# RWKV-7 recurrence: one tile's state chain beside the next tile's scores and inverse, group norm beside the scores

## The chip, the cores and the metric

The kernel runs on one core of one Trainium2 chip. The metric is the device time of one execution in microseconds (us), lower being better; it is given as the median of several runs.

## The reference

A two-part model on 1024 tokens with 1024 channels. The part that changes is the time mixing of the RWKV-7 layer: 16 heads of 64 channels, each with a 64 by 64 state `S` that goes through the tokens in order.

```
S_t = S_{t-1} diag(w_t) + (S_{t-1} a_t) b_t^T + v_t k_t^T ;  y_t = S_t r_t        (a = -kk, b = kk * a)
kk  = normalised(k * k_k) per head ;  k = k * (1 + (a - 1) * k_a) ;  decay = exp(-exp(w))
y   = layer_norm per head(y) * g + b ;  y = y + sum(r * k * r_k) * v ;  out = (y * g) @ w_o
```

Before it come the first block and the projections of r, w, k, v, a and g, after it the output product, an MLP, an attention layer and another MLP. None of them changes.

## The kernel before

The recurrence (class `Recurrence`) goes over 8 tiles of 128 tokens, each of two chunks of 64 tokens (c = 0 and 1). A tile t takes five kinds of work, and each is a generator that yields after a step, with one version for each engine:

- **elementwise(t)**: SyncE (SP) loads w, k, a, r and v of the tile from a scratch tensor (512 KB each; `load`, L1952 to L1958). VectorE (DVE) makes the running sum of the log decay (`tensor_tensor_scan`, L2018) and `kk` (L2019), ScalarE (ACT) squares `kk` (L2084) and takes exponentials (L2086, L2093, L2094) and a square root (L2089), TensorE (PE) sums norms (L1984), spreads them (L1996) and sums the bonus (L2006), DVE writes `ar`, `bk`, the decays `dec`, and the bonus times v (L2074).
- **scores(t)**, 14 steps: PE multiplies `bk` by `ar` for each chunk in four products (L2112), transposes `bk` (L2120) and v (L2128). DVE masks the scores into `m` (L2143), ACT copies their part for the inverse (L2161), the transposed `bk` (L2168) and v (L2177).
- **inverse(t)**: a triangular inverse for both chunks by doubling, 6 levels. Each level is a mask on GpSimd (POOL, L2277), products on PE (L2192), a copy on ACT (L2267) and two additions on DVE (L2245, L2246); the first uses L2230 and L2234, the last writes `inv` with L2253. After each part it calls `pump`, which lets other streams take a step.
- **chain(t)**: for each chunk four links, in order: *rhs* on PE (L2316 and L2319: state times `ar`, plus `m` times v) with its copy on ACT (L2350); *u*, the inverse times rhs (L2326), with its copy; *update*, `bt` times `vu` (L2336), which DVE adds to the state and scales (L2381, L2384); *y* (L2341) with its copy into `y_tok`. The next chunk's rhs needs the state and that copy.
- **finish(t)**, the group norm: DVE sums (L2412) and centres (L2419), ACT squares (L2449), DVE sums again (L2423), ACT takes the root (L2452), DVE scales (L2430), PE transposes in two halves (L2402), ACT scales and shifts them in 8 pieces (L2461), DVE adds the bonus (L2436) and multiplies by g (L2440).

Every engine works through its own queue strictly in the order in which `run` (L2470) writes it. Before, each tile has two stages. In the first, inverse(t) runs with elementwise(t+1) and finish(t-1) pumped in between. In the second, the eight links of chain(t) run with two steps of scores(t+1) after each link. Products of scores and inverse take four PSUM banks in turn (`main`); norms, bonus, update and transposed y take two (`side`); rhs and u share one bank and y has another, in both kernels.

SP's load of tile t+1 waits, among others, for `bonus` and for the transpose of v of tile t (L1954, L1955), and DVE's first elementwise step waits for the last of the five loads, that of v (L2017).

Of the kernel before, what the change touches and what calls it, by code (L numbers as in the profile page):

```python
# [12 lines left out]
P = 128  # L13
T = 1024
D = 1024
KT = D // P
# [5 lines left out]
C = 64  # L22
# [1863 lines left out]
class Recurrence(Phase):  # L1886


    def __init__(self, k, proj):
# [14 lines left out]
        self.m = [take(2 * T) for _ in range(3)]  # L1904
# [7 lines left out]
        self.inv, self.rhs, self.y_tok = take(T), take(T), take(T)  # L1912
        self.dec = [k.small[:, i * 2 * KT:(i + 1) * 2 * KT] for i in range(2)]
# [8 lines left out]
        self.loaded, self.g_loaded = Sig(k, "wkv_in", 16), Sig(k, "wkv_g_in", 16)  # L1922
# [22 lines left out]
    def sync(self, sp):  # L1945
# [64 lines left out]
    def elementwise_ve(self, ve, t):  # L2010
# [6 lines left out]
        ve.wait_ge(*self.loaded(("v", t)))  # L2017
# [31 lines left out]
        if t >= 2:  # L2049
            ve.wait_ge(*self.state_done(t - 2, 1))  # L2050
        ve.do.tensor_copy(self.dec[t % 2], chunks(ec_)[:, :, C - 1]).then_inc(*ew.mark(("dec", t)))
# [19 lines left out]
        y_here = self.y_t[:, :, t * P:(t + 1) * P]  # L2071
        for h in range(2):
# [29 lines left out]
    def scores_pe(self, pe, t):  # L2102
# [20 lines left out]
        for h in range(2):  # L2123
            bank = main.take(("v_turned", t, h))
            pe.wait_ge(*self.loaded(("v", t)))
# [6 lines left out]
    def scores_ve(self, ve, t):  # L2132
        k = self.k
        for c in range(2):
            n = self.chunk(t, c)
            m4 = self.m[n % 3].rearrange("p (j s n) -> p s j n", s=2, n=P)
            if n >= 3:
                ve.wait_ge(*k.mm(("y", *divmod(n - 3, 2))))
# [12 lines left out]
    def scores_ac(self, ac, t):  # L2151
        k = self.k
        for c in range(2):
# [10 lines left out]
            if n >= 3:  # L2164
                ac.wait_ge(*k.mm(("y", *divmod(n - 3, 2))))
# [133 lines left out]
    def chain_pe(self, pe, t):  # L2299
# [3 lines left out]
        for c in range(2):  # L2303
            n, rows = self.chunk(t, c), self.both[c]
            m, bt, vu = self.m[n % 3], self.bt[n % 3], self.vu[n % 3]
# [65 lines left out]
    def chain_ve(self, ve, t):  # L2371
        k, v = self.k, self.chain_v
        decay = self.dec[t % 2].rearrange("p (j c) -> p j c", c=2)
# [96 lines left out]
    def run(self, eng, elementwise, scores, inverse, chain, finish):  # L2470
        def pump_of(*streams):
            def pump():
                for s in streams:
                    next(s, None)
# [940 lines left out]
```

## Time and profile before

| | |
|---|---|
| median of 3 runs | 4249.62 us (4243.39 to 4252.41) |
| the profiled execution: its own time | 4247.5 us |
| its span, first to last instruction | 4245.7 us |
| PE busy, share of the span | 86% |
| DVE / ACT / POOL busy | 40% / 35% / 27% |
| mean granted TensorE clock | 0.91 of full speed |

A granted clock of 1.00 is 2.4 GHz, 0.50 is 1.2 GHz, and a value between is a mixture within the stretch. Times in the trace are counted from the first instruction. An engine's idle time is put down to whatever released the instruction that ended it.

### The profile page before, as it was taken

To read this page: it belongs to the slowest core of one execution; us is meant where nothing else is said; L and a number is where in the kernel's file an instruction comes from. 1 tells how busy PE (TensorE), PEld (TensorE's weight loads), DVE (VectorE), ACT (ScalarE), POOL (GpSimd) and SP (SyncE) were. 2 spreads that over 40 slices of the span, in tenths; PEclk is the share of its full clock that TensorE was granted. 3 is DMA by queue.
4 is the path that set the end of the run, shared out by engine and by line. 5 is a ranking of instruction groups with operands and counts; after the bars stand their busy time and mean duration, and the time that the engine had idled before them with its cause. 6 is when DMAs were issued, how large, how long until landed. Compare 5 with 4: busy or idle time off the path is not lost.

```text
span 4245.7 us, 58934 instructions
## 1 busy us (share of the span) xinstructions
PE 3640.4 (86%) x25664; PEld 3019.2 (71%) x25664; DVE 1691.1 (40%) x2531; ACT 1483.4 (35%) x2412; POOL 1158.2 (27%) x647
## 2 busy tenths in 40 slices
PE   6994489999958788778899999899866798999997
PEld 5873478776747777766788888678566676888885
DVE  2015434553356676646211113520177653111125
ACT  4113434454424333433311212331377533122122
POOL 3210024343311221233322223332133333221222
PEclk9996589899978889989999999899788898999998
DMA  3110022434510100122211112222100221111112
GB/s 125 60 40 8 0 99 80 139 115 138 151 63 32 62 32 32 37 100 70 65 50 50 45 50 65 94 93 82 67 30 31 75 80 64 50 50 50 45 60 85
DMA packets 129297, 282.90 MB, mean 67 GB/s; under 512 B 10864, under 2 KB 60272, under 8 KB 128912
## 3 DMA queue, kind: packets, MB, share of 16 engines
q1 hardware_dynamic: 129040, 279.13, 19.8%
q8 instruction: 203, 3.33, 0.3%
q14 instruction: 54, 0.44, 0.0%
HBM read 232.43 MB, written 46.66 MB: 66 GB/s over the span
## 4 chain that ended last, share of the span: by engine, by line
PE 73%; DVE 15%; ACT 6%; issue 2%; DMA 2%; POOL 1%; SPq 0%; DVEq 0%; ACTq 0%
PE psum L480 56%; PE psum L2192 4%; DVE arena_float L3175 2%; DMA arena_float<-scratch_v 2%; PE psum L2112 1%; PE psum L2316 1%; PE psum L3050 1%; PE psum L3029 1%; DVE tmp L2716 1%; PE psum L1984 1%; ACT x_t L703 1%; PE psum L538 1%; PE psum L2006 1%; DVE rena_float L523 1%; DVE x_t L666 1%
## 5 line engine op out<-in xcount | busy, mean ns | idle before, releaser
L480 PE MATMUL psum<-arena_float32r,arena_float32r 128*128 128x512 f32 x11328 | 2632.6, 394 | 108.4 <-POOL arena_float32r L419 46.1
L480 PEld LDWEIGHTS psum<-arena_float32r,arena_float32r 128*128 128x128 f32 x11328 | 2149.7, 190 | 582.6 <-POOL arena_float32r L419 50.3
L419 POOL TENSOR_TENSOR arena_float32r<-rena_float,arena_float32r 128x1024 fp32r<-128x1024 f32 x340 | 824.6, 2429 | 1674.7 <-ACT arena_float32r L412 1674.5
L412 ACT CAST arena_float32r<-rena_float 128x1024 fp32r<-128x1024 f32 x340 | 354.9, 1047 | 587.9 <-DMA rena_float<-in_w_down 298.4
L2716 DVE TENSOR_TENSOR tmp<-tmp 128x512 f32<-128x512 f32 x128 | 103.7, 842 | 507.6 <-ACT tmp L2703 507.6
L2192 PE MATMUL psum<-rena_float,rena_float 64*64 64x64 f32 x7168 | 247.5, 230 | 59.9 <-DVE rena_float L2246 40.8
L2192 PEld LDWEIGHTS psum<-rena_float,rena_float 64*64 64x64 f32 x7168 | 237.8, 146 | 76.1 <-issue 53.8
L2277 POOL TENSOR_TENSOR rena_float<-rena_float,const 128x512 f32<-128x512 f32 x96 | 142.3, 1490 | 503.6 <-ACT rena_float L2161 236.0
L2703 ACT ACTIVATE tmp<-psum 128x512 f32<-128x512 f32 x128 | 71.4, 597 | 465.4 <-PE psum L480 465.4
L2764 DVE TENSOR_TENSOR x_t<-x_t,psum 128x1024 f32<-128x1024 f32 (+1 forms) x64 | 61.1, 954 | 380.1 <-PE psum L480 380.1
L1595 DVE SCALAR_TENSOR_TENSOR rena_float<-x_t,vec,rena_float 128x511 f32<-128x511 f32 (+1 forms) x96 | 98.1, 1037 | 92.8 <-ACT rena_float L1588 92.8
L3125 ACT ACTIVATE arena_float<-arena_float,small 128x256 f32<-128x256 f32 (+7 forms) x128 | 98.5, 771 | 69.8 <-DVE small L3180 69.0
L2267 ACT COPY rena_float<-psum 128x512 f32<-128x512 f32 x80 | 46.3, 589 | 186.6 <-PE psum L2192 186.2
L3050 PE MATMUL psum<-arena_float32r,arena_float32r 128*128 128x512 f32 (+3 forms) x384 | 98.8, 396 | 11.7 <-POOL arena_float32r L3244 10.3
L2708 ACT CAST arena_float32r<-tmp 128x512 fp32r<-128x512 f32 x128 | 78.7, 624 | 56.7 <-DVE tmp L2716 56.7
L3175 DVE CUSTOM_DVE_ANT_0 arena_float<-psum,arena_float 128x256 f32<-128x256 f32 (+7 forms) x128 | 92.6, 755 | 14.7 <-PE psum L3050 11.0
L3061 PE MATMUL psum<-const,arena_float 128*128 128x128 f32 x288 | 49.9, 308 | 54.4 <-ACT arena_float L3133 32.2
L3243 POOL TENSOR_TENSOR arena_float32r<-x_t,arena_float32r 64x256 fp32r<-64x256 f32 x64 | 47.5, 743 | 174.4 <-ACT arena_float32r L3112 172.0
L2720 DVE TENSOR_TENSOR arena_float32r<-tmp,arena_float32r 128x512 fp32r<-128x512 f32 x128 | 84.3, 690 | 26.3 <-ACT arena_float32r L2708 22.0
L1984 PE MATMUL psum<-const,arena_float 128*128 128x2 f32 x128 | 28.6, 353 | 72.6 <-ACT arena_float L2084 72.6
L3050 PEld LDWEIGHTS psum<-arena_float32r,arena_float32r 128*128 128x128 f32 x384 | 71.1, 218 | 22.0 <-issue 11.4
L3061 PEld LDWEIGHTS psum<-const,arena_float 128*128 128x128 f32 x288 | 36.4, 158 | 70.2 <-issue 25.5
(309 smaller groups left out, 3584.8 us busy)
## 6 DMA issues: line engine op xcount, KB each, us to landing
rena_float<-in_w_up SPq DMA_DIRECT2D x80, 512.0 KB, 3.4
rena_float<-in_w_down SPq DMA_DIRECT2D x80, 512.0 KB, 3.4
rena_float<-in_w_in SPq DMA_DIRECT2D x32, 512.0 KB, 3.5
rena_float<-in_w_kv SPq DMA_DIRECT2D x24, 512.0 KB, 3.5
x_t<-in_x_t SPq DMA_DIRECT2D x32, 256.0 KB, 6.5
rena_float<-in_w_out SPq DMA_DIRECT2D x16, 512.0 KB, 3.5
rena_float<-in_w_ple_gate SPq DMA_DIRECT2D x16, 512.0 KB, 3.4
rena_float<-in_w_r SPq DMA_DIRECT2D x16, 512.0 KB, 4.2
```

The source lines that it names most:

```text
L412: ac.do.copy(self.split(i)[0], self.whole(i)).then_inc(*self.high.mark(i))
L419: po.do.tensor_tensor(low, self.whole(i), high, ALU.subtract).then_inc(*self.low.mark(i))
L480: done = pe.do.matmul(out[:, half(h if self.h is None else n % 2)], part[:, kk, cols], x[:, kk, half(h)], start=first, stop=kk == self.kt ...
L1595: ve.do.scalar_tensor_tensor(out=dst[:, first:], in0=k.x_t[:, j, h * HALF + first - 1:last - 1], scalar=k.col("a_mu_2", self.MIX[m] * KT + ...
L2192: done = pe.do.matmul(bank[rows, j * C:(j + 1) * C], lhs_t[rows, j, :], rhs[rows, j, :], start=True, stop=True, skip_group_check=True)
L2277: po.do.tensor_tensor(tiles(self.q_c[c], C), tiles(self.l_c[c], C), repeat(k.cst("levels", C, at=i * C), KT), ALU.mult).then_inc(*self.inv ...
L2716: ve.do.tensor_tensor(k.tmp[:, half(h)], k.tmp[:, half(h)], k.tmp[:, half(h)], ALU.mult).then_inc(*mlp.on_vector.mark(("square", g, n, h)))
L2720: ve.do.tensor_tensor(mlp.hidden[1][:, n, half(h)], k.tmp[:, half(h)], mlp.hidden[0][:, n, half(h)], ALU.subtract).then_inc(*k.low_v.mark( ...
L3050: done = pe.do.matmul(unit[:, c0:min(c0 + HALF, n)], q[:, s, w, at], self.proj.k_parts[:, 2 * h + s, c0:min(c0 + HALF, n)], start=w == 1, ...
L3061: done = pe.do.transpose(unit[:, j * P:(j + 1) * P], row[:, j * P:(j + 1) * P], k.ident)
L3125: ac.do.activation(row, row, ACT.Exp, bias=st[:, 2 + s:3 + s], accum_out=st[:, 4 + s:5 + s]).then_inc(*self.on_scalar.mark(("exp", h, b, s)))
L3175: ve.do.tensor_tensor_reduce(out=rows[s][:, 0:n], in0=self.score.view((h, b, s))[:, 0:n], in1=bias[:, T - n:T], scale=1.0, scalar=-3e38, o ...
```

## The change

The order in `run` is new. A tile again has two stages, but the links of the chain are spread over both:

- **score stage of t**: the 14 steps of scores(t+1), with a step of finish(t-1) after each even step, and the four links of chunk 0 of chain(t) after steps 0, 3, 6 and 9 on PE, and one step later on the other engines (`behind`).
- **inverse stage of t+1**: inverse(t+1) with elementwise(t+2) pumped in between, and the four links of chunk 1 of chain(t) at pump steps 1, 4, 7 and 9 on PE, and one later on the others.

Tile 0 has no finish beside it, the last tile's inverse stage has no elementwise, and the last tile's chain runs at the end with finish(6) beside it, followed by finish(7).

Further: `m` has four buffers in place of three and `dec` three in place of two; `y_tok` lies in `k.tmp`. v has a signal and a load of its own (`load_v`), which alone waits for the bonus and the transpose. The other four loads wait for the last use of their buffers in elementwise only, and run two tiles ahead. DVE's first step waits for the load of r, and only the bonus product and the transpose wait for v.

```diff
         def load(t):
             if t:
-                for of in (self.ew(("bk_k", t - 1)), self.side.done(("bonus", t - 1, 1)), self.ew(("dec", t - 1)), self.ew(("ar_r", t - 1)),
-                           k.mm(("v_turned", "wkv", t - 1, 1)), self.ea(("e2", t - 1))):
+                for of in (self.ew(("bk_k", t - 1)), self.ew(("rk0", t - 1)), self.ew(("dec", t - 1)), self.ew(("ar_r", t - 1)),
+                           self.ea(("e2", t - 1))):
                     sp.wait_ge(*of)
-            for name, dst in (("w", self.w_), ("k", self.k_), ("a", self.a_), ("r", self.r_), ("v", self.v_)):
+            for name, dst in (("w", self.w_), ("k", self.k_), ("a", self.a_), ("r", self.r_)):
                 sp.do.dma_start(dst, flat(name, t)).then_inc(*self.loaded.mark((name, t)))
+
+        def load_v(t):
+            if t:
+                sp.wait_ge(*self.side.done(("bonus", t - 1, 1)))
+                sp.wait_ge(*k.mm(("v_turned", "wkv", t - 1, 1)))
+            sp.do.dma_start(self.v_, flat("v", t)).then_inc(*self.v_loaded.mark(t))
...
         load(0)
+        load_v(0)
+        load(1)
+        load_v(1)
         for t in range(TT):
-            if t + 1 < TT:
-                load(t + 1)
             if t:
                 load_g(t - 1)
+            if t + 2 < TT:
+                load(t + 2)
+                load_v(t + 2)
         load_g(TT - 1)
...
+    FIRST, SECOND = (0, 3, 6, 9), (1, 4, 7, 9)
+
+    def run(self, eng, behind, elementwise, scores, inverse, chain, finish):
...
+        def beside_inverse(t, links):
+            nxt, step = elementwise(eng, t + 1) if t + 1 < TT else iter(()), itertools.count()
+
+            def pump():
+                next(nxt, None)
+                if next(step) - behind in self.SECOND:
+                    next(links, None)
+
+            inverse(eng, t, pump)
+            drain(nxt, links)
+
         drain(elementwise(eng, 0), scores(eng, 0))
-        for t in range(TT):
-            nxt = elementwise(eng, t + 1) if t + 1 < TT else iter(())
-            last = finish(eng, t - 1) if t else iter(())
-            inverse(eng, t, pump_of(nxt, last))
-            drain(nxt, last)
-            links, nxt = chain(eng, t), scores(eng, t + 1) if t + 1 < TT else iter(())
-            for _ in links:
-                next(nxt, None)
-                next(nxt, None)
-            drain(nxt)
-        drain(finish(eng, TT - 1))
+        beside_inverse(0, iter(()))
+        for t in range(TT - 1):
+            links, out = chain(eng, t), finish(eng, t - 1) if t else iter(())
+            for step, _ in enumerate(scores(eng, t + 1)):
+                if step % 2 == 0:
+                    next(out, None)
+                if step - behind in self.FIRST:
+                    next(links)
+            drain(out)
+            beside_inverse(t + 1, links)
+        out = finish(eng, TT - 2)
+        for _ in chain(eng, TT - 1):
+            next(out, None)
+        drain(out, finish(eng, TT - 1))
```

## Rows read from the trace of the kernel before

**Rows 1.** Busy time by stretch: both stages of a tile, two slow stretches.
```profile
core 0: us, PE busy (x) PEld busy (x) DVE busy (x) ACT busy (x) POOL busy (x), PEclk, DMA share, GB/s
...
1519.70:1542.40 22.70, 22.36 (x478) 20.59 (x473) 13.23 (x25) 12.22 (x25) 2.71 (x2) 1.00 0.01 3
1542.40:1599.00 56.60, 42.86 (x1030) 40.05 (x1028) 40.78 (x54) 18.65 (x31) 14.10 (x10) 0.85 0.16 58
...
1552.00:1562.00 10.00, 6.17 (x66) 6.15 (x68) 6.61 (x7) 7.19 (x10) 0.00 (x0) 0.56 0.01 2
...
1578.00:1584.00 6.00, 5.66 (x108) 5.70 (x110) 5.97 (x7) 0.59 (x1) 1.29 (x1) 0.51 0.01 3
```

**Rows 2.** Chain that ended last in the recurrence: start us, us, what.
```profile
1357.22 1.87 PE psum L2316 x64
...
1543.36 7.90 DMA arena_float<-scratch_v
1551.28 2.29 DVE arena_float L2018
1559.41 5.71 PE psum L2192 x128
...
1762.14 1.87 PE psum L2316 x64
...
1820.46 1.87 PE psum L2316 x64
```

**Rows 3.** Who waited for whom, 1307.7 to 1712.1 (five tiles): total us, times, longest.
```profile
PE psum L1984 <- ACT arena_float L2084: 33.8, 5, 7.4
...
PE psum L2192 <- DVE rena_float L2246: 29.8, 14, 3.3
```

**Rows 4.** Groups by line, DVE then ACT, same five tiles: busy us, mean ns, idle before.
```profile
L2143 DVE TENSOR_TENSOR ena_float<-psum,const 128x512 f32<-128x512 f32 x40 | 25.8, 686 | 33.1 <-PE psum L2112 32.9
L2384 DVE TENSOR_TENSOR rena_float<-rena_float,small 64x256 f32<-64x256 f32 x40 | 19.4, 484 | 1.4
...
L2381 DVE TENSOR_TENSOR rena_float<-rena_float,psum 64x256 f32<-64x256 f32 x40 | 16.7, 417 | 12.9 <-PE psum L2336 12.0
...
L2440 DVE TENSOR_TENSOR x_t<-rena_float,arena_float 128x1024 f32<-128x1024 f32 x5 | 6.1, 1211 | 0.0
...
L2350 ACT COPY ena_float<-psum 64x512 f32<-64x512 f32 x40 | 23.2, 581 | 31.8 <-PE psum L2319 28.9 <-PE psum L2341 2.3
L2461 ACT ACTIVATE rena_float<-psum,vec 128x128 f32<-128x128 f32 x40 | 15.1, 460 | 19.5 <-PE psum L2402 19.5
L2161 ACT COPY rena_float<-psum 64x256 f32<-64x256 f32 x40 | 14.6, 366 | 19.0 <-DVE ena_float L2143 19.0
...
L2089 ACT ACT_TABLE_LOAD x5 | 6.4, 1283 | 0.1
...
L2449 ACT ACTIVATE rena_float<-rena_float 128x1024 f32<-128x1024 f32 x5 | 5.2, 1042 | 0.0
```

**Rows 5.** Timeline of one tile: start us, us, engine line [idle before <-releaser].
```profile
1519.68 2.06 PE L2316 MATMUL psum<-rena_float,ena_float 64*64 64x64 f32 x64
...
1522.75 1.71 PE L2112 MATMUL psum<-rena_float,ena_float 64*128 64x128 f32 x16
...
1539.25 1.15 PE L2336 MATMUL psum<-rena_float,rena_float 128*64 128x64 f32 x32 [0.34 <-ACT rena_float L2350]
...
1543.59 1.29 DVE L2230 TENSOR_TENSOR rena_float<-rena_float,const 128x512 f32<-128x512 f32 x2
...
1575.24 2.29 DVE L2436 TENSOR_TENSOR rena_float<-rena_float,x_t 128x1024 f32<-128x1024 f32 x1
```

**Rows 6.** Timeline at both ends of the recurrence.
```profile
1230.66 2.29 DVE L2018 TENSOR_TENSOR_SCAN arena_float<-reset,arena_float 128x1024 f32<-128x1024 f32 x1 [7.51 <-DMA arena_float<-scratch_v]
...
1832.15 3.68 PE L2316 MATMUL psum<-rena_float,ena_float 64*64 64x64 f32 x64 [1.33 <-DVE rena_float L2384]
...
1857.07 1.23 DVE L2436 TENSOR_TENSOR rena_float<-rena_float,x_t 128x1024 f32<-128x1024 f32 x1 [4.16 <-ACT rena_float L2461]
```

More of the change, by code:

```diff
@@ L1 @@
+import itertools
 import math
@@ L1903, in __init__ @@
         self.bk = take(2 * T)
-        self.m = [take(2 * T) for _ in range(3)]
+        self.m = [take(2 * T) for _ in range(4)]
         self.bt = [take(T) for _ in range(3)]
@@ L1911, in __init__ @@
         self.q_c = [take(HALF) for _ in range(2)]
-        self.inv, self.rhs, self.y_tok = take(T), take(T), take(T)
-        self.dec = [k.small[:, i * 2 * KT:(i + 1) * 2 * KT] for i in range(2)]
+        self.inv, self.rhs, self.y_tok = take(T), take(T), k.tmp
+        self.dec = [k.small[:, i * 2 * KT:(i + 1) * 2 * KT] for i in range(3)]
         self.norms, self.mean, self.var = k.stats[:, 16:32], k.stats[:, 32:48], k.stats[:, 48:64]
@@ L2016, in elementwise_ve @@
         yield
-        ve.wait_ge(*self.loaded(("v", t)))
+        ve.wait_ge(*self.loaded(("r", t)))
         ve.do.tensor_tensor_scan(ec_, k.reset, w_, 0.0, ALU.mult, ALU.add).then_inc(*ew.mark(("sum", t)))
@@ L2048, in elementwise_ve @@
         ve.do.tensor_tensor(ar4[:, :, 1, :], chunks(r_), chunks(ec_), ALU.mult).then_inc(*ew.mark(("ar_r", t)))
-        if t >= 2:
-            ve.wait_ge(*self.state_done(t - 2, 1))
-        ve.do.tensor_copy(self.dec[t % 2], chunks(ec_)[:, :, C - 1]).then_inc(*ew.mark(("dec", t)))
+        if t >= 3:
+            ve.wait_ge(*self.state_done(t - 3, 1))
+        ve.do.tensor_copy(self.dec[t % 3], chunks(ec_)[:, :, C - 1]).then_inc(*ew.mark(("dec", t)))
         yield
@@ L2071, in elementwise_ve @@
         y_here = self.y_t[:, :, t * P:(t + 1) * P]
+        ve.wait_ge(*self.v_loaded(t))
         for h in range(2):
@@ L2124, in scores_pe @@
             bank = main.take(("v_turned", t, h))
-            pe.wait_ge(*self.loaded(("v", t)))
+            pe.wait_ge(*self.v_loaded(t))
             pe.wait_ge(*main.free(("v_turned", t, h)))
@@ L2135, in scores_ve @@
             n = self.chunk(t, c)
-            m4 = self.m[n % 3].rearrange("p (j s n) -> p s j n", s=2, n=P)
-            if n >= 3:
-                ve.wait_ge(*k.mm(("y", *divmod(n - 3, 2))))
+            m4 = self.m[n % 4].rearrange("p (j s n) -> p s j n", s=2, n=P)
+            if n >= 4:
+                ve.wait_ge(*k.mm(("y", *divmod(n - 4, 2))))
             for h in range(2):
@@ L2164, in scores_ac @@
             if n >= 3:
-                ac.wait_ge(*k.mm(("y", *divmod(n - 3, 2))))
+                ac.wait_ge(*k.mm(("update", *divmod(n - 3, 2), 1)))
             for h in range(2):
@@ L2304, in chain_pe @@
             n, rows = self.chunk(t, c), self.both[c]
-            m, bt, vu = self.m[n % 3], self.bt[n % 3], self.vu[n % 3]
+            m, bt, vu = self.m[n % 4], self.bt[n % 3], self.vu[n % 3]
             if n:
@@ L2372, in chain_ve @@
         k, v = self.k, self.chain_v
-        decay = self.dec[t % 2].rearrange("p (j c) -> p j c", c=2)
+        decay = self.dec[t % 3].rearrange("p (j c) -> p j c", c=2)
         for c in range(2):
@@ L2466, in finish_ac @@
         yield
[L2470 to L2474, printed above, removed]
-            return pump
+    FIRST, SECOND = (0, 3, 6, 9), (1, 4, 7, 9)
+    def run(self, eng, behind, elementwise, scores, inverse, chain, finish):
         def drain(*streams):
@@ L2510, in scalar @@
         ac.wait_ge(*self.proj.over())
[L2511 removed]
+        self.run(ac, 1, self.elementwise_ac, self.scores_ac, self.inverse_ac, self.chain_ac, self.finish_ac)
         yield
@@ L2517, in gpsimd @@
             po.do.memset(self.vu[i][0:C, :], 0.0).then_inc(*self.zeroed.mark(i))
-        self.run(po, self.nothing, self.nothing, self.inverse_po, self.nothing, self.nothing)
+        self.run(po, 1, self.nothing, self.nothing, self.inverse_po, self.nothing, self.nothing)
         yield
```

7 lines of the change are left out of this document (3 added, 4 removed).

## The prediction

> **What bounds the kernel now.** I read the busy table first. PE is busy for most of the span, so the place of the change has to be looked at by itself. The chain of waits gives the recurrence's period: from the first chain product of tile 1 to that of tile 6 are (1762.14 - 1357.22) / 5 = 81.0 us a tile [rows 2]. The stretches then split one tile: the chain stage (1519.7 to 1542.4) is 22.7 us long with PE busy for 22.4, so PE sets it; the inverse stage is 56.6 us long with PE busy for 42.9, so it has 13.7 us of PE idle, and PE's clock is 0.85 of full in it [rows 1]. The change can earn only from that stage.
>
> Who waits for whom says what the idle time is. In five tiles PE waits 33.8 us (6.8 a tile) in front of the norm products for ACT's square, and 29.8 us (6.0 a tile) for DVE's additions in the inverse [rows 3]. The first wait goes back to the DMA of v, which ends when DVE starts its scan at 1551.28 [rows 2]. The clock follows the idle: it is at 0.56 from 1552 to 1562, behind the long gap, and at 0.51 from 1578 to 1584, behind a gap in which PE waited for DVE [rows 1]. PE's work there would otherwise take about half, so these stretches hold about 3 us each.
>
> So a tile is bound by PE in one stage and by queue order, DVE and the lower clock in the other.
>
> **The change part by part.** Nothing is removed from PE or DVE; work changes place. I follow one steady tile through both new stages, with 0 at the stage's first PE instruction (1519.68 before) [rows 5].
>
> *Loads not tied to v.* Four loads now start after rk0, by my estimate over 15 us before their use, against 7.9 us of transfer [rows 2]; they cost and wait for nothing. If that cover went, the old wait would come back. v goes out after the transpose of the tile before, a whole inverse stage before its use. Behind SP's new wait for that transpose stand only the load of g, used a stage later, and the next tile's loads. In the first tile the whole idle time of 7.5 us before the scan goes [rows 6]: -7.5 us, once.
>
> *Score stage: the longest path.* It runs through ACT's and DVE's queues. First score product, rhs and second score product take 0.8 + 3.1 + 0.8 on PE (rhs from 1519.68 to the first score product at 1522.75; 16 score instructions, two steps, take 1.71) [rows 5]. DVE's mask (0.69) and ACT's copy (0.37) of that second step stand before the two rhs copies (2 x 0.58) in ACT's queue [rows 4], so u starts at 7.0 and ends at 8.1. ACT now has, before the u copies, two score copies, the group norm's square (1.04), one transposed copy (0.6) and then the root [rows 4]. The root waits for DVE's second sum, which is done by about 10.4 (centred at 7.5, square, sum), but it is also the place of a new table load: exponentials ran last, so the sqrt table comes in alone (1.28), where before one load served both roots. Root at 11.0, u copies to 12.2, update to 13.3 (1.1 [rows 5]). DVE masks the next step first (0.8 on PE, 0.7 on DVE): 14.9. Then come the eight state operations, four of 0.42 and four of 0.48 [rows 4]: 18.6. Only then DVE masks the step that ACT needs (0.7), and ACT works off its queue: copy 0.37, four pieces of the group norm (4 x 0.46 [rows 4], 1.5 by my estimate since they overlap), copy 0.37, transposed copy 0.6, four more pieces 1.5: 23.6. DVE's last two group-norm passes (1.23 where POOL is idle [rows 6], and 1.21 [rows 4]) end at 26.1, and the inverse's first DVE operation starts there. Before, it started at 1543.59 - 1519.68 = 23.9 [rows 5]. So this stage costs 2.2 us, although a whole chunk of the chain left it. The wait added for update in ACT's bt copies is long satisfied, and the fourth `m` and third `dec` cost nothing.
>
> *Inverse stage up to the first level's z product.* DVE does four operations of 0.65 and is at the scan at 28.7, where before it was there at 31.6. From scan to z are 8.1 us before (1551.28 to 1559.41) [rows 2]. The group norm's square (1.04) leaves ACT's queue there and the load of the exponential table (1.28) takes its place, so I keep 8.1. z starts at 36.8 against 39.7: -2.9. The rhs product of chunk 1 (3.1) lies in PE's gap ahead of the square.
>
> *From z to the end.* PE gains u, update and y (3 x 1.1) and loses the transposed y (an estimated 0.65 for each half, from its eight transposes beside the 16 score instructions): +2.0, inside 6.0 of waiting for DVE [rows 3]. DVE gains eight state operations (3.65) and loses three passes, one of 2.29 [rows 5] and two of about 1.2 (L2440 [rows 4] and its like): -1.0 on the side that PE waits for. The pass of 2.29 stands just in the gap before the second slow stretch [rows 1, 5]; if the clock stays up in half of the tiles that gives another -1.4. I take -2.4. Bounds: 0, if the state operations in front of the third level make the same gap; and -6.8, all 6.0 less the 2.0 that PE gains, and the whole 2.8 of the slow stretch.
>
> A steady tile: -2.9 - 2.4 = -5.3, or 75.7 us.
>
> *Ends.* Tile 0 has no group norm beside its scores: square, table load, root and eight pieces leave the path (1.0 + 1.3 + an estimated 0.2 + 3.0, less what PE then sets): -5. The last inverse stage has no elementwise and PE has few gaps in it; the score stage's +2.2 and chain products of 6.4 (3.1 + 3 x 1.1), less the transposed y (1.3) and an estimated 4.3 of gaps that they fill: +3, between 0 and +7. In the last chain, ACT's root waits behind DVE's state operations, so the y copy that the second chunk needs comes about 3 later, and two DVE passes of 1.2 stand in front of finish(7): +5.4, between 0 and +7.
>
> Sum: 6 x (-5.3) - 7.5 - 5 + 3 + 5.4 = -35.9. Against the profiled execution (4247.5, span 4245.7 and 1.8 around it, 2 below the median of three) that is 4212.
>
> The table load shows in the trace as 1.28 [rows 4], and the next activation follows it. The Trainium skill speaks against the new order here: "ScalarE: Activation LUTs", section "Rules for kernel authors", says to group functions by table set and to finish one set before switching, and its section "What ACT_TABLE_LOAD costs" gives about 2.66 us a switch, drain included. By that figure both new switches of a tile would cost 1.4 us more each, an estimate of 17 us over six tiles, and the sum would be 4229. That is inside the forecast's own range below, so it is no rival by itself.
>
> **The rivals.**
> *A, PE-bound.* Chain and scores fill all gaps, and the clock stays up. PE is busy 65.2 us a tile, of which about 5.5 are the halved clock [rows 1]; with 8 us of handoffs left a tile takes 68, that is -13: 6 x (-13) - 7.5 - 5 + 8.4 gives 4165. For it: the waits have different causes and independent work now stands in them. Against it: the DVE and ACT path above, which no filling shortens.
> *B, slower: the lower clock spreads to the score stage.* That stage ran at 1.00 because PE was busy 98% of it [rows 1]; now PE has gaps of 1 to 2.5 us. The bare last chain, with gaps of 1.3 us, shows what follows: its second rhs took 3.68 for a part that takes 2.06 [rows 5, 6]. With rhs +2, three shorter products of each chunk +0.8, and the scores on the path +0.8, a tile pays 7.6 more: +2.3, and 6 x 2.3 - 4.1 is +10: 4257. It decides from about 6 us a tile.
> *C, nothing measurable.* The score stage runs over by 7 to 8 and not 2.2, because mask, state operations and group norm alternate worse than I laid them; the period stays near 80 to 81: 4241 to 4252. For it: DVE's and ACT's queues are strictly in order.
>
> **How the numbers follow.** The forecast, 4195 to 4239, has 0.60 (per-tile terms of -8 to -0.7); A 0.15; B 0.12; C 0.13. A part of C is still below the bound for a change that can be told, 0.2% or 8.5 us (4239 to 4256). So faster 0.77, same 0.12, slower 0.11. The range is 4182 to 4250: it leaves out most of A and B, and takes in the bounds of the last three terms.
>
> **What would show it.** After the change: no DMA wait before the scan; two table loads more a tile, one in front of the root and one in front of the first exponential; u copies about 12 us after the score stage's start; the stage about 26 long to L2230; a period near 76; rhs of chunk 1 in front of the norm products. Wrong would be: a period above 80, a clock below 0.8 in the score stage (B), or a DVE that is idle in the score stage while PE never is (A).

## The result, and the profile after

The changed kernel takes 4259.91 us (median; 4257.51 to 4263.46), the kernel before 4247.77 us beside it (4243.39 to 4252.41). The ratio is 1.0028, with a 95% interval of 1.0019 to 1.0037: it is slower, by a little more than the bound of 0.2%. The forecast was 4212; rival B, at 4257, is what came. The profiled execution took 4263.46 us with a span of 4261.7, 16.0 more than before, at a granted clock of 0.90 against 0.91. It is the longest of its eleven runs, 3.5 us above their median.

The chain of waits after the change (start us, us, what) gives the period as [rows 2] did: (1766.25 - 1349.58) / 5 = 83.3 us a tile, where it was 81.0.

```profile
1349.58 2.01 PE psum L2328 x64
...
1766.25 2.01 PE psum L2328 x64
...
1828.77 1.87 PE psum L2328 x64
```

The busy time by stretch (columns as in [rows 1]) splits one tile: its score stage, its inverse stage, two parts of the score stage and one of the inverse stage.

```profile
1515.80:1545.90 30.10, 26.36 (x345) 23.87 (x343) 18.48 (x29) 14.49 (x31) 2.55 (x2) 0.72 0.05 18
1545.90:1600.50 54.60, 46.69 (x1159) 42.61 (x1154) 36.17 (x51) 18.89 (x27) 19.56 (x10) 0.84 0.14 51
1516.00:1524.00 8.00, 6.72 (x142) 6.27 (x144) 6.57 (x10) 2.37 (x6) 0.00 (x0) 1.00 0.01 2
1524.00:1542.00 18.00, 16.50 (x144) 14.75 (x140) 9.34 (x17) 8.32 (x18) 2.55 (x2) 0.53 0.01 2
1583.00:1593.00 10.00, 8.27 (x80) 5.49 (x82) 6.40 (x9) 1.17 (x2) 2.54 (x2) 0.50 0.56 207
```

PE's count of instructions in the score stage is smaller than before (345 against 478), and its busy time is larger (26.36 against 22.36). The granted clock says why: 1.00 for the first 8 us, then 0.53, which is nearly all at the lower level of 1.2 GHz. There a product takes 1.7 to 1.9 times as long (numbers below), so PE's busy time grows without more work. Before, the same stage ran at 1.00 throughout [rows 1]. The inverse stage still has a stretch at 0.50.

The timeline of the score stage (columns as in [rows 5]) has each of its handoffs.

```profile
1515.83 1.16 PE L2124 MATMUL psum<-rena_float,ena_float 64*128 64x128 f32 x8
...
1523.55 1.15 PE L2338 MATMUL psum<-ena_float,ena_float 64*64 64x64 f32 x32 [1.28 <-ACT ena_float L2362]
...
1526.30 1.28 ACT L2464 ACT_TABLE_LOAD   x1
...
1526.45 2.08 PE L2124 MATMUL psum<-rena_float,ena_float 64*128 64x128 f32 x8
...
1527.60 0.21 ACT L2464 ACTIVATE stats<-stats 128x16 f32<-128x16 f32 x1
1527.72 1.17 ACT L2362 COPY rena_float<-psum 64x512 f32<-64x512 f32 x2
...
1528.94 1.98 PE L2348 MATMUL psum<-rena_float,rena_float 128*64 128x64 f32 x32 [0.42 <-ACT rena_float L2362]
...
1533.57 0.40 DVE L2393 TENSOR_TENSOR rena_float<-rena_float,psum 64x256 f32<-64x256 f32 x1
...
1543.49 1.23 DVE L2448 TENSOR_TENSOR rena_float<-rena_float,x_t 128x1024 f32<-128x1024 f32 x1 [4.65 <-ACT rena_float L2473]
...
1545.90 1.28 DVE L2242 TENSOR_TENSOR rena_float<-rena_float,const 128x512 f32<-128x512 f32 x2
```

L2124, L2338 and L2348 were L2112, L2326 and L2336. A product of scores takes 1.16 us at the stage's start and 2.08 at 1526.45; the update takes 1.98 where it took 1.15 [rows 5]. In front of the fall PE had waited 1.28 us for ACT's copy of rhs (in front of u, L2338).

In the inverse stage the scan (L2029, was L2018) waits for no DMA any more. DVE's state operations of chunk 1 (L2393) stand in front of an addition of the inverse, for which PE waits 3.78 us; the stretch at 0.50 lies behind that gap. There is a new table load in front of the first exponential (L2098).

```profile
1548.30 2.28 DVE L2029 TENSOR_TENSOR_SCAN arena_float<-reset,arena_float 128x1024 f32<-128x1024 f32 x1
...
1550.50 2.22 DVE L2030 TENSOR_TENSOR arena_float<-arena_float,vec 128x1024 f32<-128x1024 f32 x1
...
1553.82 1.28 ACT L2098 ACT_TABLE_LOAD   x1
...
1556.84 6.42 PE L2204 MATMUL psum<-rena_float,rena_float 64*64 64x64 f32 x128 [0.86 <-ACT rena_float L2279]
...
1571.76 1.15 PE L2348 MATMUL psum<-rena_float,rena_float 128*64 128x64 f32 x32
...
1579.26 0.41 DVE L2393 TENSOR_TENSOR rena_float<-rena_float,psum 64x256 f32<-64x256 f32 x1
...
1583.72 1.97 PE L2204 MATMUL psum<-rena_float,rena_float 64*64 64x64 f32 x32 [3.78 <-DVE rena_float L2258]
...
1588.60 3.78 PE L2017 MATMUL psum<-arena_float,const 128*128 128x512 f32 x4
...
1600.53 1.16 PE L2124 MATMUL psum<-ena_float,ena_float 64*128 64x128 f32 x8
```

Who waited for whom, over five tiles (1298 to 1714; total us, times, longest), answers to [rows 3]:

```profile
PE psum L2204 <- DVE rena_float L2258: 25.5, 10, 3.8
...
PE psum L1995 <- ACT arena_float L2096: 4.9, 5, 1.0
```

PE's wait in front of the norm products fell from 33.8 to 4.9 us, that for DVE's additions from 29.8 to 25.5. So the change removed the wait at which it was aimed, 29 us in five tiles, and the time went up. That is what the experiments had to explain.

At the two ends of the recurrence [rows 6]:

```profile
1225.02 3.15 DVE L2029 TENSOR_TENSOR_SCAN arena_float<-reset,arena_float 128x1024 f32<-128x1024 f32 x1
...
1872.14 1.22 DVE L2452 TENSOR_TENSOR x_t<-rena_float,arena_float 128x1024 f32<-128x1024 f32 x1
```

### The profile page after: what moved, and what is told of

It is laid out like the page before. It is cut to its first block, busy times and chain, and to the rows that moved or that the text cites. A ratio compares the mean times of both kernels' runs of the same rounds, so it can differ in the third digit from the quotient of the medians.

```text
span 4261.7 us, 58939 instructions
## 1 busy us (share of the span) xinstructions
PE 3683.8 (86%) x25664; PEld 3057.0 (72%) x25664; DVE 1701.2 (40%) x2531; ACT 1493.4 (35%) x2422; POOL 1186.0 (28%) x647
## 4 chain that ended last, share of the span: by engine, by line
PE 72%; DVE 17%; ACT 7%; issue 2%; DMA 1%; POOL 1%; SPq 0%; DVEq 0%; ACTq 0%
PE psum L481 56%; PE psum L2204 4%; DVE arena_float L3198 2%; PE psum L2124 1%; PE psum L3052 1%; DVE tmp L2739 1%; PE psum L2017 1%; ACT x_t L704 1%; PE psum L539 1%; DVE x_t L667 1%; PE psum L1107 1%; PE psum L3073 1%; DVE rena_float L524 1%; ACT arena_float32r L413 1%; PE psum L2328 1%
## 5 line engine op out<-in xcount | busy, mean ns | idle before, releaser
L2289 POOL TENSOR_TENSOR rena_float<-rena_float,const 128x512 f32<-128x512 f32 x96 | 168.8, 1773 | 483.2 <-ACT rena_float L2173 238.7
L3073 PE MATMUL psum<-arena_float32r,arena_float32r 128*128 128x512 f32 (+3 forms) x384 | 97.4, 392 | 11.9 <-POOL arena_float32r L3267 10.3
L3198 DVE CUSTOM_DVE_ANT_0 arena_float<-psum,arena_float 128x256 f32<-128x256 f32 (+7 forms) x128 | 92.6, 755 | 14.8 <-PE psum L3073 11.2
L2731 ACT CAST arena_float32r<-tmp 128x512 fp32r<-128x512 f32 x128 | 78.6, 621 | 56.4 <-DVE tmp L2739 56.4
L3084 PEld LDWEIGHTS psum<-const,arena_float 128*128 128x128 f32 x288 | 36.2, 157 | 71.7 <-DVE small L3212 24.7
L3073 PEld LDWEIGHTS psum<-arena_float32r,arena_float32r 128*128 128x128 f32 x384 | 70.1, 216 | 22.3 <-issue 11.7
```

What stands on the lines that cost most here:

```text
L2289: po.do.tensor_tensor(tiles(self.q_c[c], C), tiles(self.l_c[c], C), repeat(k.cst("levels", C, at=i * C), KT), ALU.mult).then_inc(*self.inv ...
L3073: done = pe.do.matmul(unit[:, c0:min(c0 + HALF, n)], q[:, s, w, at], self.proj.k_parts[:, 2 * h + s, c0:min(c0 + HALF, n)], start=w == 1, ...
L3084: done = pe.do.transpose(unit[:, j * P:(j + 1) * P], row[:, j * P:(j + 1) * P], k.ident)
L3198: ve.do.tensor_tensor_reduce(out=rows[s][:, 0:n], in0=self.score.view((h, b, s))[:, 0:n], in1=bias[:, T - n:T], scale=1.0, scalar=-3e38, o ...
```

## The experiments

After the result the theory was that the new order itself is worth about what was forecast and that PE's lower clock, which PE's new gaps bring into the score stage, takes it back. The rivals: ACT's and DVE's queues alone make the stage that long, or one part of the change (loads, group norm, chain) costs what the others earn.

The table has every kernel. The score stage goes from the start of DVE's write of `inv` (L2253 before) to the start of the next inverse's first mask (L2230); the period is that from one `inv` to the next, both as means over five steady tiles; the end goes from the last `inv` to DVE's last multiplication by g. Clocks are those of the score stage of one tile; over the five tiles they go from 0.68 to 0.82 in the changed kernel and from 0.71 to 0.85 in e12_split. The kernels were timed in four groups beside the result, each with the kernel before beside it at 4246.5 to 4249.3 us, and the ratio is to that; a difference of two medians of different groups can be off by some 3 us.

| kernel | time, us | ratio to before (95%) | score stage | period | end | clock |
|---|---|---|---|---|---|---|
| before | 4247.8 | | 24.6 | 81.0 | 40.0 | 1.00 |
| after | 4259.9 | 1.0028 (1.0019 to 1.0037) | 30.6 | 83.3 | 45.5 | 0.72 |
| e3_fill | 4223.7 | 0.9941 (0.9926 to 0.9956) | 27.4 | 77.1 | 44.5 | 1.00 |
| e8_tiny | 4258.9 | 1.0025 (1.0015 to 1.0035) | 30.3 | 83.3 | 44.2 | 0.72 |
| e7_fill_score | 4240.9 | 0.9983 (0.9973 to 0.9992) | 27.4 | 80.0 | 44.7 | 1.00 |
| e1_loads | 4225.3 | 0.9946 (0.9929 to 0.9962) | 24.8 | 78.6 | 37.4 | 1.00 |
| e5_loads_fill | 4210.9 | 0.9912 (0.9895 to 0.9929) | 24.7 | 76.1 | 38.3 | 1.00 |
| e9_norm | 4271.9 | 1.0056 (1.0041 to 1.0071) | 35.9 | 85.4 | 45.5 | 0.90 |
| e12_split | 4233.2 | 0.9969 (0.9958 to 0.9980) | 22.7 | 78.0 | 44.3 | 0.85 |
| e13_split_fill | 4204.7 | 0.9904 (0.9889 to 0.9919) | 20.5 | 73.8 | 44.3 | 1.00 |
| e2_links | 4261.1 | 1.0034 (1.0023 to 1.0045) | 31.0 | 84.0 | 45.0 | 0.73 |
| e6_fill_links | 4228.5 | 0.9956 (0.9941 to 0.9971) | 27.9 | 78.0 | 45.1 | 1.00 |
| e4_noroot | 4248.7 | 0.9998 (0.9988 to 1.0007) | 29.6 | 81.9 | 40.6 | 0.72 |
| e10_late | 4255.9 | 1.0014 (1.0004 to 1.0024) | 30.9 | 82.6 | 44.4 | 0.72 |
| e11_late_fill | 4228.4 | 0.9953 (0.9938 to 0.9968) | 27.4 | 78.5 | 45.1 | 1.00 |

### Is it the clock?

**e3_fill** adds to the changed kernel products of a constant into a bank that is free, at places where PE waits: three in a score stage (in front of u, of update and of the first transposed y) and, in the inverse stage, one in front of the norm products and four in front of the products of level i = 4 (counted from 0). Nothing reads them. `fill_side` does the same in the `side` bank that comes next, once its last reader is done. The comments in the cuts of code are added here.

```diff
+    def fill(self, pe, bank, n=1):
+        for _ in range(n):
+            pe.do.matmul(bank, self.k.ident, self.k.const[:, 0:HALF], start=True, stop=True, skip_group_check=True)
...
+            if c == 0 and t + 1 < TT:      # before the waits of u and of update
+                self.fill_side(pe)
...
+            if h == 0 and t < TT - 2:      # before the first transposed y
+                self.fill(pe, self.u_bank)
...
+        if t > 1:                          # before the norm products
+            self.fill_side(pe)
...
+                if i == 4 and 0 < t < TT - 1:   # before the products of level 4
+                    self.fill(pe, self.u_bank, 1 if c else 3)
```

> The new order with filler products of 128 by 512 (about 1 us each at full clock) on PE in its gaps: one before u, one before update and one before the transposed y in the score stage, one before the norm products, four around the fourth level of the inverse. They write banks that are overwritten before anyone reads them. The lower clock as the cause: the score stage runs at 1.00, it is 26 us long as forecast, the tile takes 76 to 79, 4215 to 4235. Queue order as the cause: the fillers bring nothing or cost up to their own 2 to 4 us a tile, 4258 to 4285.

Measured: 4223.7 us, 36 less than the changed kernel. By stretch, then by timeline:

```profile
1498.60:1526.20 27.60, 23.86 (x378) 19.46 (x379) 19.07 (x29) 14.33 (x31) 2.53 (x2) 1.00 0.06 21
1526.20:1576.50 50.30, 46.18 (x1146) 40.14 (x1144) 35.42 (x50) 18.91 (x27) 20.36 (x10) 0.97 0.16 55
```
```profile
1499.69 1.16 PE L2126 MATMUL psum<-rena_float,ena_float 64*128 64x128 f32 x8
...
1506.07 1.12 PE L2317 MATMUL psum<-const 128*128 128x512 f32 x2
...
1507.42 1.15 PE L2353 MATMUL psum<-ena_float,ena_float 64*64 64x64 f32 x32 [0.23 <-ACT ena_float L2379]
...
1512.43 1.15 PE L2365 MATMUL psum<-rena_float,rena_float 128*64 128x64 f32 x32 [0.70 <-ACT rena_float L2379]
...
1526.23 1.29 DVE L2246 TENSOR_TENSOR rena_float<-rena_float,const 128x512 f32<-128x512 f32 x2
```

The added product (L2317) stands in PE's wait for the copy of rhs. PE has more work and less busy time (23.86 against 26.36), the clock is 1.00 and 0.97, and update takes 1.15 again in place of 1.98.

**e8_tiny** is the control: the same products at the same places with the same waits, of two columns in place of 512.

```diff
-            pe.do.matmul(bank, self.k.ident, self.k.const[:, 0:HALF], start=True, stop=True, skip_group_check=True)
+            pe.do.matmul(bank[:, 0:2], self.k.ident, self.k.const[:, 0:2], start=True, stop=True, skip_group_check=True)
```

> The control for the fillers: the same count, places and waits, but products of 2 columns in place of 512. If it is PE's activity that holds the clock, the clock falls as in the changed kernel: 4252 to 4264. If the places or the added waits brought the gain: 4220 to 4232.

Measured: 4258.9 us and a period of 83.3, as the changed kernel.

```profile
1512.60:1543.50 30.90, 28.54 (x381) 26.00 (x377) 19.26 (x30) 14.51 (x31) 2.54 (x2) 0.72 0.05 17
```

So neither the places nor the waits of e3 made the gain; PE's work in them did, and with it the clock.

**e7_fill_score** keeps only the three fillers of the score stage, that is, e3_fill without the last two parts of its diff.

> The new order with only the three fillers of the score stage. If the loss is mainly in the score stage, that stage is 27.5 long and the inverse stage keeps its 52.8: a period of 80.3, 4238 to 4246. If one clock gap leads to the next across both stages, the inverse stage shortens too: 4225 to 4235. If these fillers alone don't hold the clock: above 4250.

Measured: 4240.9 us: 19 of the 36 us come from the score stage's fillers, 17 from those of the inverse stage. The stage is 27.4 long as in e3_fill; the inverse stage, with a clock of 0.82 to 0.87 in the five tiles, keeps its slow stretches.

### Which part of the change costs, which earns?

**e1_loads** is the kernel before with the new loads alone: the two hunks of `load` and `load_v`, and the waits.

```diff
-        ve.wait_ge(*self.loaded(("v", t)))
+        ve.wait_ge(*self.loaded(("r", t)))
...
+        ve.wait_ge(*self.v_loaded(t))      # before the bonus product
...
-            pe.wait_ge(*self.loaded(("v", t)))
+            pe.wait_ge(*self.v_loaded(t))
```

> The old order with the loads of the change alone: v apart, four loads two tiles ahead. If the wait for v was a real part of the period, the scan starts about 3 us earlier in each of six tiles and 7.5 us earlier in the first, and PE's long gap before the norm products shrinks with it: 4220 to 4230 against 4248. If the wait only hid another one, 4245 or more. Both theories of the result (clock, queue order) leave the loads out of the loss, so neither expects this run above 4252.

Measured: 4225.3 us, 23 less than before. The chain stage stays at 1.00; the inverse stage of the tile shown is 53.3 us long in the place of 56.6 [rows 1].

```profile
1502.90:1528.20 25.30, 24.49 (x541) 22.55 (x539) 15.03 (x28) 13.31 (x27) 2.70 (x2) 1.00 0.05 14
1528.20:1581.50 53.30, 41.73 (x968) 38.90 (x964) 40.59 (x50) 17.48 (x29) 14.75 (x10) 0.81 0.16 56
```

**e5_loads_fill** is e1_loads with fillers in the inverse stage (four before the norm products, three at level i = 3, two at i = 4).

```diff
+        if t:
+            self.fill(pe, self.u_bank, 4)
...
+                if t < TT - 1 and i in (3, 4):
+                    self.fill(pe, self.u_bank, 2 if i == 3 and c else 1)
```

> The old order with the loads of the change, and fillers in PE's gaps of the inverse stage: four before the norm products, five around the third and fourth level. If the lower clock costs in this order as well (its inverse stage is at 0.81), the norm products and the first z product return to 2.0 and 4.0 us, the period falls from 78.4 by 3 to 4: 4198 to 4207. If the old order does not wait for PE there: 4222 to 4235, by the fillers' own time.

Measured: 4210.9 us, outside both expected ranges, and 14 less than e1_loads. With the clock nearly held in both (0.93 or more in every stage), the old order with the new loads is 13 us faster than the whole change (4223.7). So the clock isn't all: the new order still has a cost of its own. Of these 13 us, 6 lie at the end (44.5 against 38.3) and 5 in the five steady tiles (77.1 against 76.1).

**e9_norm** is e1_loads with the group norm moved: finish(t-1) steps after each link of the chain and its two score steps, and the inverse stage has elementwise alone.

```diff
-            last = finish(eng, t - 1) if t else iter(())
-            inverse(eng, t, pump_of(nxt, last))
-            drain(nxt, last)
+            inverse(eng, t, pump_of(nxt))
+            drain(nxt)
...
+                next(last, None)
-            drain(nxt)
+            drain(nxt, last)
```

> The old order with the loads of the change and the group norm moved beside the chain and scores, the whole chain staying there: one of the two moves of the change alone. If the group norm's operations in ACT's and DVE's queues are what takes PE's cover away and lets the clock fall, the stage grows from 24.7 to 29 or more, its clock falls below 0.9, and the run is at 4228 to 4245, above the loads alone (4225). If it is the missing second chunk of the chain that leaves the gaps, PE stays covered here, the stage grows by 2 to 4 only while the inverse stage loses as much: 4205 to 4225.

Measured: 4271.9 us, 47 more than e1_loads and 27 above the expected range. The score stage grows from 24.8 to 35.9. The timeline shows where:

```profile
1529.09 0.21 ACT L2463 ACTIVATE stats<-stats 128x16 f32<-128x16 f32 x1 [2.57 <-DVE stats L2438]
1529.21 1.17 ACT L2361 COPY ena_float<-psum 64x512 f32<-64x512 f32 x2
...
1530.48 3.68 PE L2327 MATMUL psum<-rena_float,ena_float 64*64 64x64 f32 x64 [4.39 <-issue]
```

ACT's copy of y (L2361) stands behind the root, and the root waits 2.57 us for DVE's sums, which stand behind the state operations. PE idles 4.39 us in front of the rhs of chunk 1 (the profile names no releaser, but the rhs starts 0.10 us after that copy's end), and then works at the lower level: 3.68 for a part that takes 2.06 [rows 5].

**e12_split** is the changed kernel with the chain split as it is, but most of the group norm taken back: only its steps after score steps 0 and 2 stay there, the rest goes into the inverse stage from pump step 2 on.

```diff
-                if step % 2 == 0:
+                if step in (0, 2):
                     next(out, None)
...
-            drain(out)
-            beside_inverse(t + 1, links)
+            beside_inverse(t + 1, links, out)
...
+                if at >= 2:                # in pump
+                    next(out, None)
```

> The split chain with the group norm back in the inverse stage, but for its sum, its centring and its square, which stay at the first steps of the scores because y_tok is needed again. The other of the two moves of the change, nearly alone. If the group norm's visits are what opens PE's gaps in the score stage, that stage falls from 30.5 to 23 to 26 with a clock above 0.9, the inverse stage is at 52.8 to 55: a period of 77 to 80, 4222 to 4242. If splitting the chain opens the gaps: a score stage of 28 or more, 4248 to 4262.

Measured: 4233.2 us, 27 less than the changed kernel. The score stage is 22.7 long, 7.9 less; the inverse stage takes 2.6 of that back (55.4 against 52.8, period less score stage). The clock, expected above 0.9, is at 0.71 to 0.85: the split chain, with the group norm's first steps, has the wait of 1.28 us in front of u too, and the products behind it run at the lower level. It ends sooner: y of chunk 0 takes 1.15 again, where the changed kernel's takes 1.97.

```profile
1511.75 1.15 PE L2338 MATMUL psum<-ena_float,ena_float 64*64 64x64 f32 x32 [1.28 <-ACT ena_float L2362]
...
1521.30 1.15 PE L2353 MATMUL psum<-rena_float,ena_float 128*64 128x64 f32 x32
```

**e13_split_fill** is e12_split with e3_fill's fillers, but the one before the transposed y.

> The same with the fillers before u and update of chunk 0, before the norm products and around the fourth level. If only the clock is left to gain, a period of 75 to 77, 4208 to 4222, near the old order with loads and fillers (4211); if DVE's longer work in the inverse stage sets it, 4222 to 4240.

Measured: 4204.7 us, below both expected ranges, faster than both kernels, and the lowest median of all (its interval overlaps that of e5_loads_fill). By stretch, e12_split and then e13_split_fill:

```profile
1503.20:1525.70 22.50, 19.00 (x303) 17.32 (x299) 13.56 (x23) 6.90 (x14) 1.27 (x1) 0.85 0.01 2
```
```profile
1490.40:1510.90 20.50, 18.03 (x307) 15.14 (x303) 13.61 (x24) 6.90 (x14) 1.27 (x1) 1.00 0.01 2
1510.90:1564.50 53.60, 49.70 (x1206) 43.31 (x1208) 39.54 (x55) 23.89 (x41) 16.36 (x11) 0.97 0.18 62
```

So the change comes apart as: loads -23 (e1_loads), the chain split with its ends +8 (e12_split against e1_loads), the group norm beside the scores +27 (after against e12_split); the sum is +12. The +8 of the split lies mostly at the end: its period is no longer (78.0 against 78.6), its end is 6.9 longer (44.3 against 37.4). finish(6) now stands beside the last chain, and every kernel that has it there, but for the one without the root (e4_noroot below), has an end of 44.2 or more; the three without it have 40.0 or less.

The pairs with and without fillers say roughly how much of this is the clock; the sets of fillers are not quite the same, and their own time is in it. Fillers earn 36 us in the changed kernel, 14 in e1_loads and 28 in e12_split. Of the 35 us between e1_loads and the changed kernel about 22 go when the clock is held, and 13 stay. Of the 27 for the group norm beside the scores about 8 go, and 19 stay (4223.7 against 4204.7, both at 1.00 in the score stage): they go with the stage's length, 27.4 against 20.5, which the order in ACT's and DVE's queues sets. e3_fill has one filler of 1.1 us more in that stage; what that one costs was not measured.

### Would another order within the stages mend it?

**e2_links** lets each engine take the chain's link ahead of the group norm's step.

```diff
+                if step - behind in self.FIRST:
+                    next(links)
                 if step % 2 == 0:
                     next(out, None)
-                if step - behind in self.FIRST:
-                    next(links)
```

> The new order, but in each step the chain's link goes ahead of the group norm's step, so that ACT copies u before it takes the root. Queue order as the cause: u copies come 2.4 us earlier, update and state operations with them, the period falls by 2 to 3 us in six tiles, 4242 to 4248. The lower clock as the cause: score stage stays at about 30 us because PE's work in it runs at 1.2 GHz whatever ACT does, 4256 to 4262.

Measured: 4261.1 us, no gain. The u copies come at 1523.52, 11.2 after the `inv`, ahead of the table load at 1524.72, but the clock is at 0.73 and update still takes 1.97. PE has no wait in front of update any more, only the one of 1.28 in front of u, and the clock falls all the same.

```profile
1520.85 1.15 PE L2338 MATMUL psum<-ena_float,ena_float 64*64 64x64 f32 x32 [1.28 <-ACT ena_float L2362]
...
1525.79 1.97 PE L2348 MATMUL psum<-rena_float,rena_float 128*64 128x64 f32 x32
```

**e6_fill_links** is e3_fill with that swap.

> The new order with the fillers and with the chain's link ahead of the group norm's step. If ACT's order in the score stage matters as soon as the clock stays up, the score stage falls from 27.4 to about 25 to 26: 4208 to 4217. If state operations and group norm on DVE set the stage's end either way: 4220 to 4230.

Measured: 4228.5 us, 5 more than e3_fill and a stage of 27.9. The root's place ahead of the u copies doesn't set the stage, with the clock held or not.

**e4_noroot** leaves the group norm's square root out of the changed kernel, and so its table load and the reload for the first exponential.

```diff
-        ve.wait_ge(*self.out_s(("root", t)))
+        ve.wait_ge(*v(("inverse", t)))
...
-        ac.do.activation(self.var, self.var, ACT.Sqrt).then_inc(*self.out_s.mark(("root", t)))
```

> The new order without the group norm's square root (it is left out, so the output is scaled wrongly): no visit of ACT between DVE's second sum and its scaling, and no table loads beyond those of before. Queue order with the table load as the cause: u copies 1.5 to 2.5 us earlier, first exponential 1.3 earlier, 3 to 4 us a tile, 4236 to 4244. The lower clock as the cause: 1 us a tile or less, 4253 to 4260.

Measured: 4248.7 us, between the two expected ranges and 11 less than the changed kernel; 4.9 of that lie at the end (40.6 against 45.5). A steady tile gains 1.4. The score stage stays at 29.6 with a clock of 0.72: the table loads are a minor part.

**e10_late** moves the last two links of chunk 1 in the inverse stage, so that the state operations don't stand in front of the third level's additions.

```diff
-    FIRST, SECOND = (0, 3, 6, 9), (1, 4, 7, 9)
+    FIRST, SECOND = (0, 3, 6, 9), (1, 4, 9, 11)
```

> The new order with the third and fourth link of chunk 1 two pump steps later, so that DVE's state operations stand behind the additions of the third level and not in front of them. If these operations make PE's gap of 3.8 us and the slow stretch behind it, the inverse stage falls from 52.8 to 49 to 50.5: 4238 to 4246. If elementwise fills the same place anyway: 4256 to 4262.

Measured: 4255.9 us, 4 less than the changed kernel, with intervals that overlap. The wait moved: PE now waits for the state operations in front of the bonus, which takes a `side` bank that they free.

```profile
1583.17 3.79 PE L2017 MATMUL psum<-arena_float,const 128*128 128x512 f32 x4 [2.26 <-DVE rena_float L2393]
```

**e11_late_fill** is e3_fill with these places and one filler for each chunk at level i = 4.

```diff
-                    self.fill(pe, self.u_bank, 1 if c else 3)
+                    self.fill(pe, self.u_bank)
```

> The same with the fillers (two around the fourth level in place of four). The clock is held already, so only DVE's place is left to gain: a period of 75 to 76, 4210 to 4219; if the fillers had covered all of it: 4220 to 4226. Against the old order with loads and fillers (4211) it shows what the new order is worth once the clock is out of it.

Measured: 4228.4 us, above both expected ranges and no gain over e3_fill (4223.7).

## Why the prediction was wrong, step by step

**What came as forecast.** There is no DMA wait before the scan, and the first scan starts without its 7.51 us of waiting. Two table loads more a tile, one in front of the root and one in front of the first exponential. u copies at 1527.72, 11.9 after the stage's first PE instruction; forecast about 12 (the working has them from 11.0 to 12.2; in e3_fill, at 1.00, they start at 11.5). From the first mask to z: 1545.90 to 1556.84, 10.9; forecast 36.8 - 26.1 = 10.7. The last chain: +5.5 (45.5 against 40.0); forecast +5.4. The rhs of chunk 1 lies in front of the norm products. Tile 0's score stage, without a group norm, is 2.4 shorter (22.3 against 24.7); forecast 2.2 - 5 = -2.8.

**The step that failed: the score stage at full clock.** The longest path was forecast to reach L2230 after 26.1 us, and took 1545.90 - 1515.83 = 30.1, or 29.7 in the mean of the five steady tiles. All its products carry durations from a stage at 1.00 [rows 5]. In e3_fill, at 1.00, the same path takes 1526.23 - 1499.69 = 26.5, fillers included. So the queues' order was laid out rightly and sized to 0.4 us; what was wrong was to take the clock of before for a stage whose PE would wait at several places. I had written that down as rival B, with the last chain's 3.68 [rows 6] as its evidence, and gave it 0.12. More of it was there: before, the stretches with gaps of PE were the ones at 0.56 and 0.51 [rows 1], and the change was to bring such gaps into a stage that had none. With the clock held in both stages (e3_fill) 36 of the 48 us between forecast and result are gone.

B's price, a period of 83.3, was measured to the digit, but by chance. Its 7.6 us a tile were rhs, three products of each chunk and the scores at the lower level. Of these only the scores and chunk 0's update and y came (1.98 and 1.97), and u in one tile of five; both rhs of a tile and all products of chunk 1 ran at full clock in the steady tiles. Measured against the forecast, 3.6 us a tile are in the score stage, 0.4 from there to z (11.1 in the mean), and 3.6 behind it, which is the next step.

**From z to the end of the inverse.** Forecast 75.7 - 36.8 = 38.9, measured 1600.53 - 1556.84 = 43.7 in the tile shown, which is 1.4 longer than the mean tile, and 42.5 in the mean (41.0 before). I took -2.4 with 0 as the upper bound, "if the state operations in front of the third level make the same gap". They made it: 3.78 us of PE waiting for DVE, and then 10 us at 0.50. The bound itself was too low: it left the work behind the gap at the durations of before. The slow stretch there was 6 us long [rows 1] and is now 10. In the tile shown, products of the inverse behind the gap take 1.97 where the same 32 take 1.15 at full clock, and the bonus product takes 3.78 (L2017) where it took 1.98 (L2006). What PE gained there, the products of chunk 1, stayed at full clock (update 1.15, L2348).

```profile
1589.21 1.98 PE L2006 MATMUL psum<-arena_float,const 128*128 128x512 f32 x4 [0.30 <-DVE arena_float L2067]
```

With fillers in front of this place too (e3_fill against e7_fill_score) 17 us of the whole come back; moving the state operations alone (e10_late) gave 4 at most, since the next wait, for their bank, takes the place.

**Smaller terms.** The first inverse stage is 4.6 shorter (51.0 against 55.6), forecast -7.5: the scan starts earlier, but DVE and POOL now run side by side there, and the scan takes 3.15 for 2.29 [rows 6]. The last tile, from its predecessor's `inv` to its own, takes 5.3 more (63.6 against 58.3), forecast +3.

**The sum.** Five steady tiles are off by 7.6 each, 38; tile 0 by 4 (75.5 after, 81.6 before, forecast -5.3 - 5); the first inverse stage by 3, the last tile by 2, and 2 stand in front of the first mask. That makes 49 of the 50 between the forecast of -36 and the recurrence's end, which lies 1873.36 - 1859.55 = 14 later.

**The table loads.** In the trace the load at 1526.30 takes 1.28 and the root starts at 1527.60, right behind it; leaving the root out earned 1.4 us in a steady tile. The Trainium skill, "ScalarE: Activation LUTs", section "What ACT_TABLE_LOAD costs", gives 2.66 us a switch with a drain; here no drain of that size shows, and the measured 1.28 decides. The rule to finish one table set before switching (the page's section "Rules for kernel authors") points the right way, since the kernel without the root is 11 us faster, but the page's price isn't what made this change slow.

**What would have been the better question.** The forecast went stage by stage and didn't ask what each part of the change would earn alone. The loads alone earn 23 us, and moving the group norm to the scores costs 27 to 47. Taking most of it back costs the inverse stage 2.6 us a tile and earns the score stage 7.9 (e12_split).

What stays open: e3_fill, with its clock held, is 13 us behind e5_loads_fill, of which 6 lie at the end, and 19 behind e13_split_fill, where the score stage is the difference (27.4 against 20.5, with 3.6 of it taken back by the inverse stage). That the group norm's visits to ACT and DVE make this difference is shown; which single visit costs how much was not measured. The end's 6 to 7 us from finish(6) beside the last chain could be had back in e13_split_fill by another place for it; this wasn't tried.

## What to carry to other kernels

A stage in which PE is busy for 98% is worth keeping: work from other engines' queues that is moved beside it opens gaps, and the price is more than the gaps: products behind them ran at half the clock (fillers in the score stage alone earned 19 us of 4260 back), and the queues' order cost about as much again with the clock held (19 us between e3_fill and e13_split_fill). Cost such a move with durations from a stretch at the lower level, and test it with products of a constant in the gaps, with a control of two columns that leaves places and waits alike. Of a change of several parts, forecast what each part earns alone: here the plainest part, loads untied from the last tensor, gained 23 us by itself, and another part lost more.

## What the runs showed that was not expected

**Busy by the records is not enough for the clock.** From 1524 to 1542 PE was busy for 16.50 of 18.00 us and was granted 0.53; what went before was a stretch at 1.00 with 6.72 busy of 8.00 and a wait of 1.28 us. Fillers of 512 columns raised the stage to 1.00 with PE busy for 23.86 of 27.60 (e3_fill), fillers of two columns left it at 0.72 with 28.54 busy of 30.90 (e8_tiny). So the prediction's reason for the 1.00 of before, PE busy for 98% of the stage, isn't one that these runs bear out. They don't show by what measure the chip decides.

**DVE and POOL can slow each other where they overlap.** Since the scan no longer waits, DVE's product for `kk` runs beside POOL's masks: 2.22 us (L2030) in the tile above, and POOL's four masks beside it take 9.33 us:

```profile
1546.73 9.33 POOL L2289 TENSOR_TENSOR rena_float<-rena_float,const 128x512 f32<-128x512 f32 x4 [5.33 <-DVE rena_float L2242]
```

Before, with POOL idle at that time, the same product took 1.20 (lines of the kernel before, five tiles; columns as in [rows 4]):

```profile
L2019 DVE TENSOR_TENSOR arena_float<-arena_float,vec 128x1024 f32<-128x1024 f32 x5 | 6.0, 1200 | 0.0
```

The Trainium skill, "SBUF — State Buffer", section "Who interferes with whom", says that a DVE instruction with two SBUF inputs contends with a GpSimd instruction that reads SBUF; these rows agree, with about 1 us for this pass and for POOL's masks (2.33 each; 1.27 for the one at 1540.13, with DVE idle). Not every pass that overlaps is slowed: at 1575.91 one of the same shape (L2065) took 1.21 beside a mask. The slowed product stands between the scan and the square that PE's norm products wait for, so it took part of what the earlier scan had gained.
